# Fourier mixer: tokens t and 512-t added or subtracted ahead of the transform over the tokens, with later modulation steps

### What does this kernel compute?

```python
def fourier_mixer(h, w_o):                 # h: (1, 512, 1024), 4 groups of 256 features
    B, S, D = h.shape
    hg = h.astype(jnp.float32).reshape(B, S, FOURIER_GROUPS, FOURIER_GROUP_DIM)
    f = jnp.fft.fftn(hg, axes=(1, 3), norm="ortho").real.astype(h.dtype)
    return f.reshape(B, S, D) @ w_o

def second_block(x, c, ...):
    c_act = jax.nn.silu(c)
    for i in range(2):
        mod = c_act @ w_ada[i] + b_ada[i]
        sh1, sc1, g1, sh2, sc2, g2 = jnp.split(mod, 6, axis=-1)
        h = modulate(rmsnorm(x, norm_mix_g[i]), sh1, sc1)
        m = fourier_mixer(h, w_fourier_out[0]) if i == 0 else retention_mixer(...)
        x = x + g1[:, None, :] * m
        h = modulate(rmsnorm(x, norm_ffn_g[i]), sh2, sc2)
        x = x + g2[:, None, :] * swiglu(h, w_ffn_in[i], w_ffn_out[i])
    shf, scf = jnp.split(c_act @ w_ada_final + b_ada_final, 2, axis=-1)
    return modulate(rmsnorm(x, final_norm_g), shf, scf)
```

### What was edited?

- Tokens t and 512-t have the same cosine and opposite sines. `dft1` reads the tokens 257 to 511 in reverse order; ahead of `dft2`, ScalarE scales the mirrored half and VectorE adds it to the first half (for the cosine rows) or subtracts it (for the sine rows). `dft2` then sums over 256 rows, and token 256 comes in as a product of one row with a row of +1 and -1.
- Only two of the four table chunks are loaded.
- `ada_columns`, which folded modulation vector 4 over the partitions on TensorE during the `ple` product, is gone: the vector is folded by VectorE (`ada_fold`) and ScalarE (`ada_move`) after `dft2`. The eight `ada` steps that VectorE did in and after `dft2` are now in `down0b`, and the later vectors move by as much.

```diff
+N_LOAD = _c
+N_CHUNK = N_LOAD + 2
...
+        MID = S // 2 + 1
...
+                r = c + min(max(c - CH["dft2"], 0), 2)
+                src = W[r] if at.i is None else W[bass.ds(at("chunk", r), 1), :, :].rearrange("a p n -> (a p) n")
...
@@ ScalarE: gate_post (and the same two parts in VectorE's xg_low) @@
-                ins = act.activation(XH[:, m, :], X[:, m, :], ACT.Identity, bias=zero,
-                                     scale=gs[:, KD + m:KD + m + 1])
+                for dst, src in ((XH[:, m, 0:MID], X[:, m, 0:MID]), (XH[:, m, MID:S], X[:, m, S - 1:MID - 1:-1])):
+                    ins = act.activation(dst, src, ACT.Identity, bias=zero, scale=gs[:, KD + m:KD + m + 1])
...
-            for z in range(2 * NH):
-                wait_tile(act, flat, t1 + z)
-                for h in range(2):
...
+            def mirrored(g):
+                wait_tile(act, flat, t1 + 2 * g + 1)
+                src, dst = banks[:, BANK[t1 + 2 * g + 1], :], FM[:, g % 2, :]
+                act.activation(dst[:, 2 * P:S], src[:, 2 * P:S], ACT.Identity, bias=zero, scale=rcol[:, 3:4])
+                if g == 0:
+                    act.wait_ge(mid_ready, 1)
+                act.activation(dst[:, 0:2 * P], src[:, 0:2 * P], ACT.Identity, bias=zero, scale=r_mid)
+                act.activation(half_hi_row[0:1, 2 * P * g:2 * P * g + P + 1], src[0:1, 0:P + 1], ACT.Identity,
+                               bias=zero[0:1], scale=rcol[0:1, 2:3]).then_inc(z_mirrored, 1)
+
+            def sums_hi(g):
+                act.wait_ge(z_sum, g + 1)
+                act.activation(a_hi[:, 2 * g, :], banks[:, BANK[t1 + 2 * g], :], ACT.Copy).then_inc(z_hi, 1)
+
+            mirrored(0)
+            for g in range(1, NH):
+                mirrored(g)
+                sums_hi(g - 1)
+            split_w(flat, c0 + 4, free=True)
+            sums_hi(NH - 1)
...
+                if n == 2:
+                    ada_move(4)
...
@@ VectorE @@
-                if m == 2:
-                    ada_out(AUX["ada4"], 4)
...
+            def token_pairs(g):
+                dve.wait_ge(z_mirrored, g + 1)
+                low, high = banks[:, BANK[td + 2 * g], :], banks[:, BANK[td + 2 * g + 1], :]
+                for h in range(2):
+                    for first, last, op in ((0, P + 1, ALU.add), (P + 1, 2 * P, ALU.subtract)):
+                        part = slice(2 * P * h + first, 2 * P * h + last)
+                        ins = dve.scalar_tensor_tensor(out=low[:, part], in0=low[:, part], scalar=rcol[:, h:h + 1],
+                                                       in1=FM[:, g % 2, part], op0=ALU.mult, op1=op)
+                ins.then_inc(z_sum, 1)
+                row = slice(2 * P * g, 2 * P * g + P + 1)
+                read_out(dve.scalar_tensor_tensor(out=half_lo_row[0:1, row], in0=high[0:1, 0:P + 1],
+                                                  scalar=rcol[0:1, 2:3], in1=half_hi_row[0:1, row].bitcast(fp32),
+                                                  op0=ALU.mult, op1=ALU.subtract), td + 2 * g + 1)
+
+            def sums_lo(g):
+                dve.wait_ge(z_hi, g + 1)
+                read_out(dve.tensor_tensor(a_lo[:, 2 * g, :], banks[:, BANK[td + 2 * g], :],
+                                           a_hi[:, 2 * g, :].bitcast(fp32), ALU.subtract), td + 2 * g)
+
+            token_pairs(0)
+            for g in range(1, NH):
+                token_pairs(g)
+                sums_lo(g - 1)
+            sums_lo(NH - 1)
...
-            ada(k=2)
...
-            ada(k=3)
+            ada_fold(4)
             for n in range(8):
                 if n >= 3:
                     if n == 3:
-                        dve.wait_ge(aux_free, AUX["ada4"] + 1)
+                        ada_collect(4)
+                        dve.wait_ge(ada_made, 1)
...
-                        residuals(t, range(KD - 1), g0 + 5, v)
+                        for m in range(KD - 1):
+                            residuals(t, (m,), g0 + 5, v)
+                            if m < 4:
+                                ada(k=2)
...
@@ TensorE @@
-                    if m == 3:
-                        ada_columns(flat, AUX["ada4"], 4)
...
             def sine_sums(g):
-                wait_bank(flat, t1 + 2 * g)
-                for tt in range(TB):
-                    wait_read(pe, flat, td + 2 * g + tt // 2)
-                    token_sums(banks[:, BANK[t1 + 2 * g], 0:NF], g, tt, slice(P, 2 * P), *table(g, tt, 0))
+                t = t1 + 2 * g
+                wait_bank(flat, t)
+                wait_read(pe, flat, td + 2 * g)
+                for h in range(2):
+                    o = 2 * P * h + P
+                    mm = token_sums(banks[:, BANK[t], 0:NF], a_hi[:, 2 * g, o:o + P], a_lo[:, 2 * g, o:o + P], h, 0,
+                                    (g, h) == (0, 0), h == 1)
+                mm.then_inc(sine_done, 1)
 
             def cosine_sums(g):
...
+                for h in range(2):
+                    o = 2 * P * h
+                    token_sums(out, a_hi[:, 2 * g, o:o + P], a_lo[:, 2 * g, o:o + P], h, 1, False, False)
+                if g == 0:
+                    pe.wait_ge(signs, 1)
+                wait_read(pe, flat, td + 2 * g + 1)
+                middle_token(out, slice(2 * P * g, 2 * P * g + P)).then_inc(tile_ready, 2)
```

More of the change, by code:

```diff
@@ L67 @@
 _c = 0
-for _name, _n in (("body", 8 * NH), ("out", 8), ("ple", 2), ("gate", 8), ("dft1", 1), ("dft2", 4), ("fout", 8),
+for _name, _n in (("body", 8 * NH), ("out", 8), ("ple", 2), ("gate", 8), ("dft1", 1), ("dft2", 2), ("fout", 8),
                   ("up0a", 24), ("down0a", 12), ("up0b", 20), ("down0b", 10),
@@ L73 @@
     _c += _n
-N_CHUNK = _c
+N_LOAD = _c
+N_CHUNK = N_LOAD + 2
 TI = {}
@@ L105 @@
 _c = 0
-for _name, _n in (("pre", 1), ("body", 7 * NH), ("post", 1), ("ada4", 1), ("ple", 1), ("four", 1), ("fshift", 1), ("edge", 1),
+for _name, _n in (("pre", 1), ("body", 7 * NH), ("post", 1), ("ple", 1), ("four", 1), ("fshift", 1), ("edge", 1),
                   ("ffn0", 1), ("rnorm", 1),
@@ L215, in build @@
         XH, XL = b_hi, b_lo
+        MID = S // 2 + 1
+        half_hi_row, half_lo_row = (b[:, 8:10, :].rearrange("p k s -> p (k s)") for b in (b_hi, b_lo))
+        alternating = b_hi[0:1, 11, 0:NF]
+        r_mid = small[:, 21:22]
         RPRE, RPRE2 = area(16), area(17)
@@ L276, in build @@
         hid_t, hid_hi, hid_ready = (sem(n) for n in ("hid_t", "hid_hi", "hid_ready"))
+        signs, mid_ready, z_mirrored, z_sum, sine_done = (
+            sem(n) for n in ("signs", "mid_ready", "z_mirrored", "z_sum", "sine_done"))
         x_scaled, x_done = sem("x_scaled"), sem("x_done")
@@ L398, in _ @@
             assert pos == [CH["ple"] + 4, 5 * KD]
-            straight(*[0] * 8, 1, 1, 0, 0, 0, 1, 1, 1, 1, 1, 1)
-            assert pos[1] == 6 * KD
+            until(CH["dft2"])
+            straight(0, 0)
             until(CH["up0a"] + 10)
-            turns(6 * KD // 4, 4, 1)
+            turns(7 * KD // 4, 4, 1)
             until(CH["up1a"] + 10)
             turns(2 * KD // 4, 4, 1)
-            until(N_CHUNK)
-            assert pos == [N_CHUNK, N_ADA * KD], pos
+            until(N_LOAD)
+            assert pos == [N_LOAD, N_ADA * KD], pos
             for done, count, part, first, last in ((half_done, 2, FRONT, 0, 2), (half_done, 4, FRONT, 2, 4),
@@ L434, in _ @@
                 lo_part(flat, c)
-            n = N_CHUNK // 4
+            n = N_LOAD // 4
             with pool.Fori(0, n - 1) as i:
@@ L439, in _ @@
                     lo_part(at, 4 + s)
-            for c in range(4 * n, N_CHUNK):
+            for c in range(4 * n, N_LOAD):
                 lo_part(flat, c)
@@ L448, in split_w @@
             def split_w(at, c, first=False, free=False):
-                if c >= N_CHUNK:
+                if c >= N_LOAD:
                     return
@@ L474, in vector, with ada_move @@
                 return lambda m: mod[:, KD * g + m:KD * g + m + 1]
+            def ada_move(g, at=flat):
+                act.wait_ge(ada_folded, at("vector", g - 3))
+                for b in range(4):
+                    for q in range(4):
+                        ins = act.activation(ada_quads[32 * q:32 * q + 32, :, b], ada_part[32 * b:32 * b + 32, q:32:4],
+                                             ACT.Copy)
+                ins.then_inc(ada_moved, 1)
             def split_squares(v):
@@ L712, in _ @@
                     sum_high()
+                    act.activation(alternating[:, 0:NF - 2:2], ones[0:1, 0:P], ACT.Copy)
+                    act.activation(alternating[:, 1:NF - 2:2], ones[0:1, 0:P], ACT.Copy, scale=-1.0)
+                    act.activation(alternating[:, NF - 2:NF], ones[0:1, 0:2], ACT.Copy).then_inc(signs, 1)
                 if n == 1:
@@ L754, in sine_rows @@
                 t = t0 + 2 * g
-                wait_tile(act, flat, t)
+                act.wait_ge(sine_done, g + 1)
                 src, edge = banks[:, BANK[t], 0:NF], aux[g * P // NH:g * P // NH + 1, 0:NF]
```

(155 more changed lines are left out.)

1 line of the change is left out of this document (removed).

### What does the profiler show before the change?

The page is one execution under the profiler, slowest core; times in us unless marked ns, Lnnn a source line. Parts: engine busy times, 40 slices in busy tenths (PEclk is TensorE's granted clock), DMA queues, the critical chain, the costliest instruction groups (busy, mean ns, idle before and its releaser), DMA issues.

```text
span 1538.2 us, 21352 instructions
## 1 busy us (share of the span) xinstructions
PE 1526.9 (99%) x7242; PEld 1276.9 (83%) x7242; DVE 786.8 (51%) x1176; ACT 632.4 (41%) x1038; POOL 876.3 (57%) x1040
## 2 busy tenths in 40 slices
PE   9999999999999999999999999999999999999997
PEld 7888888898888888888888888888889888888886
DVE  7887787876654544541554435356257454011113
ACT  7444444674533333323444334253345333122223
POOL 6555557556577766775454535526435766555551
PEclk9999999999999999999999999999999999999999
DMA  7544455335355555542232322213312553222321
GB/s 247 178 145 165 167 192 191 110 110 178 122 180 205 196 190 181 199 150 96 101 103 69 108 69 94 95 52 96 95 55 83 205 205 123 96 96 95 95 82 55
DMA packets 58267, 202.99 MB, mean 132 GB/s; under 512 B 6496, under 2 KB 8544, under 8 KB 58208
## 3 DMA queue, kind: packets, MB, share of 16 engines
q1 hardware_dynamic: 56912, 198.87, 37.8%
q10 hardware_dynamic: 1296, 3.30, 0.6%
HBM read 200.05 MB, written 2.10 MB: 131 GB/s over the span
## 4 chain that ended last, share of the span: by engine, by line
PE 78%; POOL 11%; issue 9%; ACT 0%; DMA 0%; DVE 0%; SPq 0%; POOLq 0%; DVEq 0%; ACTq 0%
PE banks L1785 21%; PE banks L1789 21%; PE banks L1788 21%; POOL w_lo L423 11%; PE banks L2270 2%; PE banks L2269 2%; PE banks L2266 2%; PE banks L1801 2%; PE banks L1804 2%; PE banks L1805 2%; PE banks L2306 1%; PE banks L2304 1%; PE banks L2305 1%; PE banks L2293 0%; PE banks L2292 0%
## 5 line engine op out<-in xcount | busy, mean ns | idle before, releaser
L423 POOL TENSOR_TENSOR w_lo<-w_raw,w_hi 128x256 fp32r<-128x256 f32 x1028 | 868.9, 877 | 627.8 <-ACT w_hi L455 627.7
L455 ACT ACTIVATE w_hi<-w_raw 128x1024 fp32r<-128x1024 f32 x257 | 269.9, 1057 | 582.6 <-PE banks L1785 518.8
L1785 PE MATMUL banks<-a_hi,w_lo 128*128 128x512 f32 x1224 | 479.2, 391 | 0.1
L1789 PE MATMUL banks<-a_hi,w_hi 128*128 128x512 f32 x1224 | 476.7, 389 | 0.0
L1788 PE MATMUL banks<-a_lo,w_hi 128*128 128x512 f32 x1224 | 476.6, 389 | 0.0
L1785 PEld LDWEIGHTS banks<-a_hi,w_lo 128*128 128x128 f32 x1224 | 230.1, 188 | 47.6 <-issue 0.8
L1789 PEld LDWEIGHTS banks<-a_hi,w_hi 128*128 128x128 f32 x1224 | 229.8, 188 | 47.8
L1788 PEld LDWEIGHTS banks<-a_lo,w_hi 128*128 128x128 f32 x1224 | 229.9, 188 | 47.3 <-issue 0.2
L1785 PE MATMUL banks<-b_hi,w_lo 128*128 128x512 f32 x562 | 219.6, 391 | 0.0
L1789 PE MATMUL banks<-b_hi,w_hi 128*128 128x512 f32 x562 | 218.8, 389 | 0.0
L1788 PE MATMUL banks<-b_lo,w_hi 128*128 128x512 f32 x562 | 218.8, 389 | 0.0
(11 more groups left out here) (300 smaller groups left out, 1708.4 us busy)
## 6 DMA issues: line engine op xcount, KB each, us to landing
w_raw<-in_W SPq DMA_DIRECT2D x258, 512.0 KB, 3.5
ada_raw<-in_ADA SPq DMA_DIRECT2D x112, 512.0 KB, 4.2
X<-in_XT SPq DMA_DIRECT2D x8, 256.0 KB, 6.3
scr<-in_DECAY ACTq DMA_DIRECT2D x4, 448.0 KB, 3.9
out<-X SPq DMA_DIRECT2D x7, 256.0 KB, 2.2
w_raw<-in_W SPq DMA_DIRECT2D x2, 256.0 KB, 3.9
scr<-in_PT ACTq DMA_DIRECT2D x1, 512.0 KB, 4.8
scr<-in_ROPE ACTq DMA_DIRECT2D x1, 512.0 KB, 4.5
```

Of the source, the lines that this page charges most:

```text
L423: pool.tensor_tensor(w_lo[:, c % RING, part], w_raw[:, c % RING, part], w_hi[:, c % RING, part].bitcast(fp32), ALU.subtract).then_inc(wlo, 1)
L455: act.activation(w_hi[:, c % RING, :], w_raw[:, c % RING, :], ACT.Copy).then_inc(whi, 1)
L1785: mm = pe.matmul(out, lo, x_hi, start=first, stop=False)
L1789: mm = pe.matmul(out, hi, x_hi, start=False, stop=last)
```

### How fast was the old version?

| what | value |
|---|---|
| median of 3 runs | 1541.06 us |
| the profiled execution: its own time, its span | 1540.15 us, 1538.2 us |
| PE busy | 1526.9 us (99%) x7242 |
| DVE busy | 786.8 us (51%) |
| ACT busy | 632.4 us (41%) |
| POOL busy | 876.3 us (57%) |
| granted TensorE clock in all 40 slices | full |
| from HBM | 200.05 MB read, 131 GB/s |

### Faster or slower?

New time over old: 1.0077, so slower.

The changed kernel takes 1552.84 us (median of 6 runs, 1551.3 to 1554.55) against 1540.88 us before in the same comparison: ratio 1.0077, 95% interval 1.0064 to 1.009, which is 12 us slower. The profiled execution took 1554.55 us, its span is 1552.8 us.

A forecast was written before the change was run, and what follows sets the result against it. TensorE, busy 99% of the span, was taken to bound the kernel. 1.8 us from the fold plus 1.5 us from the earlier projection made 3.3 us: 1537.7 us, range 1535.0 to 1540.6.

The forecast's parts named there:

- The work moved to down0b falls into VectorE's idle time: In down0b: the modulation steps moved there fit where VectorE is idle, with no time added to the sum.
- 1.8 us for the fold, since the gate product has its inputs early enough: In the ple product: removing TensorE's fold of modulation vector 4 (1.84 us) gains 1.8 us, the gate product's inputs being early.
- 5.7 us of matmuls, 1.5 us left: Token sums: 108 matmuls become 64, at most 5.7 us; a longer chain between the products leaves 1.5 us gained.
- the two waits of 2.6 and 2 us: Between the dft products: first product's last tile starts 2.6 us later, sine sums 2 and 3 wait about 2 us more.
- The second wait: Ahead of sine sums 2 and 3: about 2 us more, since the last tile takes the same longer way.
- The way to the other side that was named: Pairing on PSUM costs twice, projection 3 us later, a norm delayed 2 us: 1544.3 us; chance 0.09 for slower by over 0.2%.

### Why was the prediction wrong?

The forecast was 1537.7 us (1535.0 to 1540.6), 3.3 us faster; the kernel became 12 us slower (1552.84 us after 1540.88 us).

- **"The work moved to down0b falls into VectorE's idle time": this is the step that failed, and the main cause.** The sentence, on the eight steps that add up modulation vectors, looks at VectorE alone and misses what its steps release. The loads of modulation rows and of weights are issued in one sequence, each load of modulation rows waits for a VectorE step, and the steps were moved behind the first residual of `down0b`, which VectorE can't do until TensorE has finished the first tile. For 36 us no load was issued. TensorE ran out of weights behind its matmul at 724.72 us, stood still for 8.0 us, and did the next nine matmuls at half the clock. With the six loads of modulation rows put behind the weights, and every VectorE instruction left in place, the kernel took 1542.03 us, 10.8 us less: this is nearly all of the 12 us.
- **"1.8 us for the fold, since the gate product has its inputs early enough": mis-sized, the runs show no gain clear of noise.** The fold of one modulation vector on TensorE was taken out ahead of the gate product. That product's inputs were early, but the norm inside it was not: VectorE's sum of squares ended only 0.7 us before TensorE needed it. Without the fold TensorE waited there for VectorE (1.0 us) and then for GpSimd's weights (0.6 us). With the fold put back (and the loads mended) the kernel took 1542.44 us, 0.4 us more than without it, where 1.8 us had been forecast, and the runs of the two overlap; in the traces the stretch up to `dft1` is 53.85 us without the fold and 53.89 us with it.
- **"5.7 us of matmuls, 1.5 us left": the wait was seen, the gain was not there.** The pairing takes 44 matmuls out of the second product (5.7 us) and lengthens the chain of ScalarE and VectorE ahead of it. The last tile of the first product was forecast to start 2.6 us later and started 2.8 us later, by its distance from the start of that product.
  - The forecast's own sum is off: of the 5.7 us, 4.2 (32 matmuls) lie ahead of the end of the sums for one feature of each group (`edge_sums`), which came at 338.13 us. With the two waits of 2.6 and 2 us added, 338.13 - 4.2 + 4.6 us is 338.5 us, not the 337.4 us written, which takes 1.1 of the 1.5 us.
  - The clock had no price. Behind a stop of 3.5 us it was granted at half for 27 matmuls, 2.6 us in the changed kernel's profile. The second wait, forecast with 2 us, then did not come at all; with the loads mended and the clock held it was 0.9 us. So the two don't add up: holding the clock gave back 0.8 us of the kernel's time.
  - The product of one row for token 256 was mis-sized. I counted its two matmuls like the others at 0.13 us; they take 0.43 us together, and the matmuls next to them are held up too, about 0.4 us each time in all, five times over.
  - So the pairing alone came to 1542.18 us, 1.0 us above before. With the loads mended and the clock held by idle matmuls the whole change took 1541.20 us, the time of before: by that run's rows the 5.7 us go to a start of the last tile 3.1 us later, the second wait of 0.9 us, and about 2 us for the one-row products.
- The way to the other side that was named (pairing on PSUM at twice the cost, 1544.3 us) is not what happened: the four pairing instructions of a group took 1.1 us, as forecast. The moved steps were named there too, but as a norm delayed by 2 us and not as delayed loads.

On the clock the Trainium skill, "TensorE: Matmul & The Clock Gate", section "HAM oscillation — how this bites in real kernels", describes a kernel in which TensorE waits for a DMA, loses its clock and starts the next piece cold. The trace agrees: 0.50 of the clock behind the 8.0 us without weights, for 4 us.

What is left open: how long the clock stays at half. In the `dft1` stage it was 6 us in the changed kernel and less in the profile with the loads mended (0.60 from 329.4 to 333.0 us); after the waits at the gate's norm it fell in one execution (0.53) and not in another with the same waits. Open too is what makes the one-row product dear: its single row, the change of shape, or the wait ahead of it; no run separates them.

### What carries over to other kernels?

When work of an engine moves, follow not only its inputs and its idle time, but what it releases: here a buffer of two, the load behind it, and every load that is issued after that one in the same sequence. In a kernel that one engine bounds, price a stop above its length, since the clock may follow, and price removed work only up to the slack of the next wait, which the rows show as the distance between a producer's end and the bound engine's need. To find such a block in a profile, look for a gap in the issues of the loads, not for a busy engine.

### What did the runs show of the hardware?

- The granted clock fell to 0.50 behind stops of 3.5 us (`dft1`) and 8.0 us (`down0b`), and matmuls of 512 columns then started every 0.43 us in `down0b` instead of 0.23. It did not fall behind the stop of 0.64 us in the kernel before, and behind two waits of 1.0 and 0.6 us it fell in one execution and not in another. Thirty matmuls that nobody reads, put into the wait for the first bank in `dft1`, kept it at 1.00 (without them the wait was 3.3 us and the clock fell).
- Two matmuls with one row of weights and 258 columns, put between matmuls of 128 rows, were no cheaper than full ones: from the start of the first to the start of what came behind them it was 0.43 us, where two of 128 rows take 0.24 us.
